# Order of the accumulator reads and the low halves on VectorE in the second block's merge

**Trace summary.** One profiled execution on the slowest core, in us unless ns is written; L12 is line 12 of the kernel. 1 busy time (PEld: TensorE's weight loads), 2 busy tenths in 40 slices (PEclk: granted clock), 3 DMA queues, 4 the chain that ended last, 5 costly groups with the idle time before them and its releaser, 6 DMA issues.

```text
span 1768.9 us, 32547 instructions
## 1 busy us (share of the span) xinstructions
PE 1671.3 (94%) x12576; PEld 1523.3 (86%) x12576; DVE 1159.3 (66%) x2124; ACT 811.0 (46%) x1227; POOL 98.4 (6%) x124
## 2 busy tenths in 40 slices
PE   8899889999999996998999888999999999999997
PEld 1799878999999994797889787899999999999996
DVE  0656555677755548754579899766666666666665
ACT  1433346466644454733321796444444444444443
POOL 0000000012200000130025000000000000000000
PEclk9899899999999997998999999999999999999999
DMA  8666222455554541200433203555555555555552
GB/s 322 240 243 257 96 96 96 169 182 187 187 172 144 189 167 48 96 27 26 167 119 120 72 25 137 190 182 184 189 188 190 190 186 183 184 184 188 190 190 107
DMA packets 38538, 278.94 MB, mean 158 GB/s; under 512 B 4400, under 2 KB 4528, under 8 KB 5040
## 3 DMA queue, kind: packets, MB, share of 16 engines
q1 hardware_dynamic: 35136, 254.82, 40.4%
q0 software_dynamic: 2304, 16.78, 2.4%
q10 hardware_dynamic: 1008, 6.05, 0.9%
HBM read 276.58 MB, written 1.05 MB: 157 GB/s over the span
## 4 chain that ended last, share of the span: by engine, by line
PE 84%; DVE 8%; ACT 4%; issue 2%; DMA 1%; DVEq 0%; SPq 0%; POOL 0%; ACTq 0%; POOLq 0%
PE ps L447 84%; DVE piece L1614 2%; ACT piece L1176 1%; DMA ring<-in_stream 1%; DVE arena L1940 1%; DVE pconst_sb L2271 1%; DVE cols L2271 0%; DVE late L2271 0%; ACT arena L1210 0%; DVEq L2271 0%; ACT arena L1284 0%; ACT arena L1404 0%; ACT L1206 0%; DVE arena L1704 0%; DVE arena L1960 0%
## 5 line engine op out<-in xcount | busy, mean ns | idle before, releaser
L447 PEld LDWEIGHTS ps<-h_r,piece 128*128 128x128 f32 x5664 | 708.3, 195 | 31.6 <-issue 21.8
L447 PE MATMUL ps<-h_r,piece 128*128 128x256 f32 x5664 | 716.6, 287 | 16.0 <-DVE piece L1614 9.6
L1614 DVE TENSOR_TENSOR piece<-ring,piece 128x1024 fp32r<-128x1024 f32 x434 | 534.5, 1239 | 281.5 <-ACT piece L1176 281.4
L1176 ACT ACTIVATE piece<-ring 128x1024 fp32r<-128x1024 f32 x432 | 452.7, 1056 | 388.3 <-PE ps L447 375.2
L447 PE MATMUL ps<-piece,late_r 128*128 128x512 f32 x1536 | 370.2, 392 | 1.4 <-DVE late_r L2293 1.4
L447 PEld LDWEIGHTS ps<-piece,late_r 128*128 128x128 f32 x1536 | 281.3, 189 | 55.1 <-issue 1.8
L2288 DVE TENSOR_TENSOR late<-late,arena 128x256 f32<-128x256 f32 x113 | 72.1, 638 | 117.6 <-ACT late L1572 117.6
L1572 ACT ACTIVATE late<-ps 128x256 f32<-128x256 f32 x113 | 43.5, 385 | 200.6 <-PE ps L447 200.6
L447 PE MATMUL ps<-arena 64*64 64x64 f32 (+6 forms) x904 | 90.4, 319 | 25.7 <-DVE arena L1973 8.9
L447 PE MATMUL ps<-arena,ring 128*128 128x256 f32 x480 | 110.5, 380 | 1.6 <-DVE arena L1681 1.6
L447 PEld LDWEIGHTS ps<-arena 64*64 64x64 f32 (+3 forms) x904 | 69.3, 177 | 42.6 <-issue 15.2
(11 more groups left out here) (311 smaller groups left out, 1702.0 us busy)
## 6 DMA issues: line engine op xcount, KB each, us to landing
ring<-in_stream SPq DMA_DIRECT2D x240, 1024.0 KB, 4.8
arena<-in_mod POOLq DMA_DIRECT2D x16, 1024.0 KB, 5.8
arena<-in_const ACTq DMA_DIRECT2D x1, 2256.0 KB, 8.8
arena<-in_const ACTq DMA_DIRECT2D x1, 1648.0 KB, 7.5
xres<-in_xT SPq DMA_DIRECT2D x1, 1024.0 KB, 10.1
arena<-in_xT SPq DMA_DIRECT2D x1, 1024.0 KB, 12.1
arena<-in_subk ACTq DMA_DIRECT2D x1, 1024.0 KB, 4.8
out<-arena SPq DMA_DIRECT2D x2, 512.0 KB, 2.7
```

Of the source, the lines that this page charges most:

```text
L447: mm_last[0] = nc.tensor.matmul(*args, **kw)
L1176: A(piece[:, 0, c % 3], ring[:, p % RING, s], ACT.Copy).then_inc(S["hi_ready"], 1)
L1614: TT(piece[:, 1, c % 3], ring[:, p % RING, s], piece[:, 0, c % 3].bitcast(F32), ALU.subtract).then_inc(S["lo_ready"], 1)
```

**Old kernel.**

| what | value |
|---|---|
| time, median of 3 runs (lowest, highest) | 1762.27 us (1762.22, 1770.49) |
| the profiled execution | 1770.71 us, span 1768.9 us |
| TensorE busy | 1671.3 us, 94% of the span |
| VectorE busy | 1159.3 us, 66% |
| ScalarE busy | 811.0 us, 46% |
| mean granted TensorE clock | 0.973 of full speed |
| chain that ended last | 84% TensorE, 8% VectorE, 4% ScalarE, 1% DMA |

**Computes.**

```python
y_rw = _rwkv7(z_rw, ...)                 # (1, 256, 512), ends in a norm over heads of 64, scale, bias, gate
y_ml = _mlstm(z_ml, ...)                 # (1, 256, 512)
gate = jax.nn.sigmoid(z_gate + gate_b[l]).reshape(bsz, t_len, N_BRANCH, d)
merged = gate[:, :, 0, :] * (y_rw @ p_rw[l]) + gate[:, :, 1, :] * (y_ml @ p_ml[l])
x = x + merged @ w_out[l]
x = x + _peer(_rmsnorm(x, norm2_g[l]), peer_w_q[l], peer_sub_keys[l], peer_u[l], peer_v[l])
return _rmsnorm(x, final_g)
```

**Modification.**

`merge_pages` makes the mLSTM function read one turn per call in place of two, and VectorE's order changes. Before, behind the head norm, it made both low halves of the first p_rw page, then the low parts of y, then read the last two mLSTM turns. Now it reads the third mLSTM turn, makes the first low half, reads the fourth turn, makes the low parts of y and then the second low half. The first two turns are read in the same place as before. No other engine's program changes.

```diff
-            pm_page, pr_page = merge_pages(("pm", "pr"), (2, 2), (8, 0), gates2, mg2)
+            pm_page, pr_page = merge_pages(("pm", "pr"), (4, 2), (8, 0), gates2, mg2)
 
             def pm_between():
                 split(PAGE["pm"] + 1)
                 pm_page(0, 0)
+                pm_page(1, 0)
 
             head_norm(yT, rw_tmp, 2, 6, (2, 3), 64, pm_between, "part_in", (gT, bon))
-            split(PAGE["pr"])
+            pm_page(2, 0)
+            low(PAGE["pr"], 0)
+            pm_page(3, 0)
             lo_part(2, yT, y_r, "y_ready")
-            pm_page(1, 0)
+            low(PAGE["pr"], 1)
             stage("pr", 2, pr_page)
             lo_part(4, mg2, mg2_r, "mg_ready")
```

**Forecast.** Where the change acts, VectorE was taken to hold TensorE. An earlier start of 2.3 us plus 1.5 from the clock, less a new wait of 0.15, gave about 3.6 us and a forecast of 1758.7 us, range 1757.5 to 1762.5.

**Effect.** The edit hardly moved the run time (-0.28%).

| | before | after |
|---|---|---|
| median of 20 executions each | 1768.84 us | 1762.80 us |
| lowest to highest | 1761.92 to 1771.96 | 1758.00 to 1768.26 |
| ratio after to before | | 0.9972, 95% interval 0.9959 to 0.9986 |
| span of the profiled execution | 1768.9 us | 1756.4 us |
| mean granted TensorE clock in it | 0.973 | 0.982 |

The change makes the kernel faster by 0.28%, with an interval of 0.14 to 0.41% (about 2.5 to 7.3 us). Neither kernel has one time: both spread over 10 us, and the first three executions of the kernel before, with their median of 1762.27 us, mostly came from the lower end of its spread.

What follows compares the result with a forecast made beforehand.

Steps and rivals of the forecast that it cites:

- The earlier start: At the first p_rw page: TensorE starts at about 841.25 in place of 843.52, or 2.3 us sooner.
- The clock: First 24 p_rw matmuls: after a shorter idle stretch they take 2.9 us in place of 4.4, another 1.5 us.
- The new wait: First p_rw page: second low half ends at 844.25, against 844.15 for the first piece, costing at most 0.15 us.
- The sum: Whole gain, in the merge: 2.3 + 1.5 - 0.15, about 3.6 us, with what follows moving up whole.
- The slower side: Second p_rw piece and the page reloading its ring slot: held longer than the start gains, giving about 1764 us.
- the level from which the sum was taken: Whole kernel: 1762.27 us, the median of three executions, from which 3.6 was taken to forecast 1758.7 us.

**Why the prediction was right in its sum and wrong in its time.**

**The cause.** The gain that the traces show, 3.65 us in the merge, comes almost wholly from one read of an accumulator. TensorE could not start the p_rw products before VectorE had emptied the accumulator of the third mLSTM result, and VectorE did that last. The gain has two parts: TensorE starts 2.39 us sooner, and behind the shorter idle stretch its clock stays up, which is worth 1.3 us. With only this read put directly behind the head norm, the stretch from the last head-norm addition to the first w2 matmul fell from 18.80 to 15.20 us; the whole change has 15.15. With only the second low half moved back and the reads left late, it was 17.76, and TensorE still started about 0.1 us behind the end of the first late read. The medians fell by more, from 1768.84 to 1762.80 us; what lies beyond the 3.65 is taken up below.

**The earlier start: right.** It was forecast at 2.3 us and measured 2.39 (from 4.87 to 2.48 us behind the start of the last head-norm addition). Adding up VectorE's durations in their new order was enough for this, since nothing else held TensorE: the low half of the piece, made right behind the read, was what it started on.

**The clock: right in kind, a little too large in size.** Forecast was another 1.5 us, because the granted clock would no longer fall to half behind a short gap. The first 24 p_rw matmuls went from 4.31 to 2.98 us, which is 1.33; the forecast had put 4.4 us in place of 4.31 and 2.9 in place of 2.98. Filling the old idle time with useless matmuls, with VectorE's order unchanged, gave 1.38 us by itself. The clock stood at 1.00 behind 1.14 us of idle time and fell to 0.50 with 3.51 us. That a single gap of 1.2 us would leave it up was a guess from a stretch of 20 us with 1.6 us of idle time, whose longest single gap was 0.78 us; it came true in both kernels that read early. The Trainium skill, "TensorE: Matmul & The Clock Gate", section "The HAM clock gate (the 'warmup' mystery)", says that the clock gate follows how busy TensorE has lately been and names two states, half and full. The traces agree on the two levels, with 0.50 (844 to 846 us) and 1.00 (847 to 850 us) behind the gap of 3.51 us.

**The new wait: smaller than the bound.** The later second low half was given at most 0.15 us. The first p_rw piece took 2.98 us, against 2.94 in the kernel with the idle time filled, where both low halves were ready early: about 0.04 us. Another 0.07 goes behind it, as the gain is 3.72 us at the second p_rw piece and 3.65 at w2. The sum was forecast at about 3.6 us and is 3.65 in the trace. Behind w2 the two executions take 911.45 and 911.33 us, so nothing was given back.

**The slower side: did not come.** The fear was that the later low half would hold back the page that reloads its ring slot. The merge got shorter by 3.65 us, and the stretch behind w2 took 911.33 us against 911.45, so no late page cost time.

**The step that failed: the level from which the sum was taken.** The forecast of 1758.7 us was 1762.27, the median of three executions, less 3.6, and the range ended at 1762.5. The median after is 1762.80. Twenty executions of the kernel before have a median of 1768.84 us, between 1761.92 and 1771.96; the two lowest of the three were at the bottom of that spread. The warning was at hand: the third execution took 1770.49 us and the profiled one, whose rows gave the 3.6 us, 1770.71; the sum made no use of either. Less 3.6, the median of the twenty gives 1765.2 us, so with the right level the forecast would have been 2.4 us too high. The lowest execution moved from 1761.92 to 1758.00 us, close to the forecast 3.6, but another 13 executions of the kernel before reached down to 1760.71, so that nearness is partly luck.

**What the medians add.** They differ by 6.0 us, and the ratio gives 2.5 to 7.3; the trace accounts for 3.65, inside that interval. The other 2.4 us are not shown to come from the change. What the traces show is that the clock alone moves the time by more than this ahead of the merge: five traces whose instructions are the same up to there come to it between 829.92 and 838.92 us, with nearly equal idle time of TensorE (66.0 to 68.4 us). The kernel after was profiled in an execution close to its fastest (1758.19 us, lowest 1758.00). Whether the two sets of executions differ in this part only by chance stays open. With only the read moved the median was 1767.40 us over 10 executions, 4.6 above the whole change, though the merge took the same time within 0.05 us; so what parts those two medians is not in the merge of these traces either, and it, too, stays open.

**What to carry to other kernels.**

Look for the accumulator read that an engine does last although the other engine waits for it first: one early read of 0.68 us was worth 3.60 us here, as it shortened a gap and also kept the clock up behind it. When a gap is shortened, price the matmuls behind it at both clock levels, by rows of the trace. When the given executions differ by more than the effect, forecast the difference from the trace, set the level by all executions (the profiled one too), and compare stretches between two marks, since medians of 10 and 13 executions could not resolve 3.6 us.

**What the runs showed of the hardware that was not expected.**

- A gap of 2.37 us was followed by a fall of the granted clock, and the fall came more than 1 us after TensorE had started again: it starts at 841.81, the clock is 1.00 up to 843 and 0.50 from 844. It cost about as much as behind a gap of 3.51 us: the first 24 matmuls took 4.27 us against 4.31. Behind 1.14 us the clock did not fall, in two kernels.
- The length of a gap did not settle it. Elsewhere in the kernel a gap of 2.16 us was followed by a fall before the change, while the same gap, 2.17 us there, left the clock at 1.00 in the trace after the change. First before, then after, each with the matmuls behind the gap and a window from inside them:

```profile
358.27 13.24 PE L447 MATMUL ps<-h_r,piece 128*128 128x256 f32 x96 [2.16 <-ACT h_r L1343]
359.00:360.00 1.00, 1.00 (x7) 1.00 (x6) 1.00 (x4) 1.00 (x3) 0.00 (x0) 0.50 0.99 422
```

```profile
354.17 5.99 PE L447 MATMUL ps<-h_r,piece 128*128 128x256 f32 x48 [2.17 <-ACT h_r L1343]
355.00:356.00 1.00, 1.00 (x10) 1.00 (x10) 1.00 (x4) 1.00 (x4) 0.00 (x0) 1.00 0.99 422
```

- Even a stretch in which the profile shows TensorE busy throughout (120 to 160 us) is granted 0.91 in one execution and 1.00 in another. The Trainium skill, "TensorE: Matmul & The Clock Gate", section "The HAM clock gate (the 'warmup' mystery)", says that how many matmuls run at the low clock at the start of a kernel differs from run to run of the same kernel. These traces show such a difference well inside the kernel, with 9.0 us between the earliest and the latest arrival at the merge behind the same instructions.
